# Start of a two-layer encoder kernel: other queues and another order for x, constants and norm means

### What is the reference?

```python
# D_MODEL 1024, two layers, 1024 prompt rows + 32 sample rows, two conditioning vectors c
mod = jax.nn.silu(c) @ w_ada + b_ada                      # w_ada: 1024 x 6144
sh1, sc1, g1, sh2, sc2, g2 = jnp.split(mod[:, None, :], 6, axis=-1)
h = _rmsnorm(x, norm1_g) * (1.0 + sc1) + sh1
proj = h @ w_in                                           # q, k, v, gate of three mixers
...
x = x + g1 * (mix @ w_out)
h = _rmsnorm(x, norm2_g) * (1.0 + sc2) + sh2
x = x + g2 * (jnp.square(jax.nn.relu(h @ w_up)) @ w_down)
```

### Which lines change?

Three things move. First, x is issued before the adaLN weights, parts 0 and 2 by ScalarE and parts 1 and 3 by SP; the constants (9 transfers), the vectors of both layers (12 transfers) and the constant rows are no longer issued by ScalarE but by SP, between the adaLN k blocks. Secondly, TensorE makes the three norm means between k blocks 5 and 6 of adaLN instead of behind block 7. Thirdly, GpSimd begins on the first q weights of a layer (`slot == 4`) only when all 24 items of h are there; the first two raw units come behind all k blocks.

```diff
+    def x_load(e, z):
+        c0 = slice(z * (KB * T // X_PARTS), (z + 1) * (KB * T // X_PARTS))
+        e.dma_start(x[:, c0], I["x"][:, c0]).then_inc(x_in[z], 16)
...
-            for k in range(4):
+            for z in range(1, X_PARTS, 2):
+                x_load(sp, z)
+            for k in range(3):
+                nat_load(k)
+            for dst, name in CONSTS:
+                sp.dma_start(dst, I[name]).then_inc(const_in, 16)
+            for k in range(3, 6):
+                nat_load(k)
+            for li in range(L):
+                for dst, name in LAYER[li]:
+                    sp.dma_start(dst, from_layer(name, li)).then_inc(layer_in, 16)
+            for k in range(6, KB):
                 nat_load(k)
             raw_load(0, 0)
             raw_load(1, 1)
-            for k in range(4, KB):
-                nat_load(k)
+            sp.dma_start(scr_rows, I["c_rows"]).then_inc(rows_in, 16)
             sp.wait_ge(cond_ready, 2)
...
                     if slot == 4:
                         begin(pool, li, RET)
+                        pool.wait_ge(lo_ready, 2 * li * 24 + 24)
...
                 for k in range(KB):
+                    if k == 6:
+                        pe.wait_ge(const_in, 16 * len(CONSTS))
+                        for g in range(GROUPS):
+                            stat(0, g)
                     pe.wait_ge(nat_in[k], 16)
...
-                pe.wait_ge(const_in, 16 * len(CONSTS))
-                for g in range(GROUPS):
-                    stat(0, g)
                 pe.wait_ge(row_kept, 2)
...
-            for z in range(X_PARTS):
-                c0 = slice(z * (KB * T // X_PARTS), (z + 1) * (KB * T // X_PARTS))
-                act.dma_start(x[:, c0], I["x"][:, c0]).then_inc(x_in[z], 16)
-                if z == 0:
-                    act.wait_ge(c_in, 16 * len(FIRST))
-                    A(cond_e[:], cond[:], ACT.Exp, scale=-1.0, bias=zero).then_inc(cond_exp, 1)
-            for dst, name in CONSTS:
-                act.dma_start(dst, I[name]).then_inc(const_in, 16)
-            for li in range(L):
-                for dst, name in LAYER[li]:
-                    act.dma_start(dst, from_layer(name, li)).then_inc(layer_in, 16)
-            act.dma_start(scr_rows, I["c_rows"]).then_inc(rows_in, 16)
+            for z in range(0, X_PARTS, 2):
+                x_load(act, z)
+            act.wait_ge(c_in, 16 * len(FIRST))
+            A(cond_e[:], cond[:], ACT.Exp, scale=-1.0, bias=zero).then_inc(cond_exp, 1)
```

### Where does the old version spend its time?

One profiled execution on the slowest core, in us unless ns is written; L12 is line 12 of the kernel. 1 busy time (PEld: TensorE's weight loads), 2 busy tenths in 40 slices (PEclk: granted clock), 3 DMA queues, 4 the chain that ended last, 5 costly groups with the idle time before them and its releaser, 6 DMA issues.

```text
span 3501.4 us, 49993 instructions
## 1 busy us (share of the span) xinstructions
PE 3312.4 (95%) x19286; PEld 2967.5 (85%) x19286; DVE 1736.1 (50%) x3073; ACT 950.4 (27%) x1698; POOL 875.8 (25%) x478
## 2 busy tenths in 40 slices
PE   6999988799989999999999999989999999999998
PEld 3978887566779999999998788976677899999997
DVE  4735256564467555555583452236544733333335
ACT  3132111475342111111131310137634311111112
POOL 1312213121222223232322113222212222322321
PEclk8999998899999999999999999999999999999999
DMA  5511557633311222222222114672340111111111
GB/s 202 176 34 60 183 185 251 184 72 76 71 43 67 85 78 83 79 72 84 72 72 68 34 55 136 190 209 55 72 92 25 43 37 48 42 48 42 43 47 68
DMA packets 135684, 313.64 MB, mean 90 GB/s; under 512 B 52716, under 2 KB 73524, under 8 KB 132448
## 3 DMA queue, kind: packets, MB, share of 16 engines
q1 hardware_dynamic: 90848, 224.38, 21.5%
q10 hardware_dynamic: 44672, 87.03, 7.6%
HBM read 240.24 MB, written 57.90 MB: 85 GB/s over the span
## 4 chain that ended last, share of the span: by engine, by line
PE 82%; DVE 7%; ACTq 4%; DMA 3%; ACT 2%; issue 2%; SPq 1%; DVEq 0%; POOL 0%; POOLq 0%
PE ps L1346 19%; PE ps L1321 18%; PE ps L1262 9%; PE ps L994 6%; PE ps L1049 4%; PE ps L1239 3%; PE ps L1132 3%; PE ps L1175 3%; PE ps L1195 3%; PE ps L1297 2%; PE ps L976 2%; PE ps L1018 1%; DMA crossed<-straight 1%; DVE act_lo L2357 1%; PE ps L924 1%
## 5 line engine op out<-in xcount | busy, mean ns | idle before, releaser
L747 POOL CAST w_hi<-raw 128x1024 fp32r<-128x1024 f32 x212 | 229.4, 1082 | 2128.5 <-PEq L1352 489.4
L2170 DVE SCALAR_TENSOR_TENSOR x<-ps,mod,x 128x352 f32<-128x352 f32 (+2 forms) x768 | 354.5, 488 | 434.4 <-PE ps L1346 345.6
L750 POOL TENSOR_TENSOR w_lo<-raw,w_hi 128x1024 fp32r<-128x1024 f32 x212 | 528.7, 2494 | 36.7 <-POOL w_hi L747 36.7
L1346 PE MATMUL ps<-act_hi,w_hi 128*128 128x352 f32 x1536 | 500.9, 326 | 8.4 <-DVE act_lo L2357 8.4
L1346 PE MATMUL ps<-act_lo,w_hi 128*128 128x352 f32 x1536 | 497.9, 324 | 0.0
L1346 PE MATMUL ps<-act_hi,w_lo 128*128 128x352 f32 x1536 | 495.4, 323 | 0.0
L1321 PE MATMUL ps<-h_hi,w_hi 128*128 128x352 f32 x1344 | 434.8, 323 | 10.1 <-DVE x L2170 7.7
L1321 PE MATMUL ps<-h_lo,w_hi 128*128 128x352 f32 x1344 | 431.0, 321 | 0.0
L1321 PE MATMUL ps<-h_hi,w_lo 128*128 128x352 f32 x1344 | 431.0, 321 | 0.0
L1812 ACT ACTIVATE relu_b<-ps,consts 128x352 f32<-128x352 f32 x192 | 106.5, 555 | 1140.2 <-PE ps L1321 1120.7
L1262 PE MATMUL ps<-pT,vb 128*128 128x512 f32 (+5 forms) x1080 | 400.1, 460 | 8.5 <-ACT pT L1726 8.5
(11 more groups left out here) (220 smaller groups left out, 6091.0 us busy)
## 6 DMA issues: line engine op xcount, KB each, us to landing
raw<-in_w SPq DMA_DIRECT2D x212, 512.0 KB, 3.6
ada_next<-in_w_ada SPq DMA_DIRECT2D x48, 512.0 KB, 4.2
ada_w<-in_w_ada SPq DMA_DIRECT2D x24, 512.0 KB, 5.8
kb<-scr_k SPq DMA_DIRECT2D x36, 328.0 KB
kb<-scr_k SPq DMA_DIRECT2D x60, 164.0 KB
qb<-scr_q SPq DMA_DIRECT2D x36, 264.0 KB
ada_nat<-in_w_ada_first SPq DMA_DIRECT2D x8, 1024.0 KB, 20.7
qb<-scr_q SPq DMA_DIRECT2D x60, 132.0 KB
```

The costliest lines, as they stand in the source:

```text
L747: pool.tensor_copy(hi, raw[:, uc % 2, 0:width]).then_inc(pool_hi, 1)
L750: pool.tensor_tensor(lo, raw[:, uc % 2, 0:width], hi.bitcast(F32), ALU.subtract).then_inc(w_ready, 1)
L1346: last = mm(ps[:, i % 6, 0:GW], w[:, k * 256 + o * 128:k * 256 + o * 128 + 128], (act_lo if low else act_hi)[:, k * T + g * GW:k * T + (g ...
L2170: last = v.scalar_tensor_tensor(xs, ps[:, bank, a - g * GW:b - g * GW], gs, xs, ALU.mult, ALU.add)
```

### How long did it take before?

| what | value |
|---|---|
| median of 3 runs | 3504.78 us (3503.18 to 3505.64) |
| the profiled execution, its own time | 3503.22 us |
| its span in the trace | 3501.4 us |
| PE busy over the span | 3312.4 us (95%) |
| DVE, ACT, POOL busy | 1736.1, 950.4, 875.8 us |
| chain that ended last, by engine | PE 82%, DVE 7%, ACTq 4%, DMA 3%, ACT 2%, issue 2% |
| DMA queues q1 and q10 | 224.38 MB and 87.03 MB |
| `ada_nat` loads | 8 x 1024 KB, 20.7 us median from issue to landing |
| x loads | 4 x 1056 KB, 12.7 us median |

### Did it help?

New time over old: 0.9951, so close to no change.

| | before | changed |
|---|---|---|
| median | 3505.21 us (6 runs, 3503.18 to 3508.71) | 3489.48 us (6 runs, 3486.92 to 3492.87) |
| ratio to before | | 0.9951, 95% interval 0.9941 to 0.9961 |
| profiled execution, its own time | 3503.22 us | 3488.69 us |
| its span | 3501.4 us | 3486.9 us |
| first product with h starts | 68.42 us | 52.73 us |

The change makes the kernel 15.7 us faster, about 0.5%. The chain of waits of the changed kernel, first 160 us (start us, us, what), answers to the earlier trace rows: ScalarE's sequencer is gone from it, and TensorE's adaLN products (L851) and the means (L864) stand there instead.

What follows compares the result with a forecast made beforehand. The prediction took ScalarE's own sequencer, issuing constants and layer vectors until 38.79 us, to bound the start. It summed 12.6 (adaLN path) + 3 (held split) + 0.5 (clock) = 16 us, so 3489 us, range 3484 to 3496.

Steps and rivals of the forecast that it cites:

- the main mechanism: Start of kernel: ScalarE's sequencer issues constants and layer vectors until 38.79 us; after the change squares begin at about 9 us.
- The path through adaLN: Start of kernel: loads and adaLN become the path, transposes start at about 48.5 us instead of 61.12, 12.6 us gained.
- The held split in layer 0: First products with h: GpSimd's split of the first q weights, put behind h, no longer slows them; about 3 us go.
- just in time: GpSimd before the first product with h: splits of units 0 to 2 come later, to about 48 us.
- In layer 1 I expect nothing over 0.5 us: Layer 1: the change was expected to give no effect over 0.5 us there.
- 0.5 for the clock: Behind the idle time at the start: part of the slow clock should go as well, 0.5 us.
- The way to the other side: SP queue: 21 small transfers delay k blocks and raw units 29 us; first h product near 76, 3512 us; slower 0.03.

### Why the prediction came out right, and where its steps were off

The forecast was 3489 us (3484 to 3496) and the time is 3489.48 us, 15.7 us less than before. The direction, the size and the main mechanism held. One step missed, two of the moves gave nothing measurable, and in layer 0 two sizes were off in ways that cancelled. That the sum met the time to half a microsecond is luck, as the paragraph on the sum shows.

**Main cause: ScalarE no longer issues the small transfers.** The forecast said that ScalarE's own sequencer bounds the start, since it issued constants until 38.79 us and only then squared x. The forecast counted 21 of them; there are 22. With these transfers moved to SP in the old kernel, and the first two weight units put behind the k blocks of adaLN (its eight 1 MB loads and their products), the first product with h came at 55.46 us instead of 68.42 and the kernel took 3492.6 us against 3505.4, a gain of 12.8 us. Up to 2.1 us of it can come from the order of the loads, since TensorE ended the k blocks at 42.4 instead of 44.5 us. With all the rest of the change kept and only these transfers put back on ScalarE it took 3503.2 us; there the squares again began at 36.23 us, and the early place of the means added to the loss. The issuing isn't cheap on SP either: in the changed kernel one of them took 4.31 us, but SP has no arithmetic to do. For DMAs started from several engines the Trainium skill (DMA: Bandwidth & Descriptors, section Issuing engines are not separate DMA queues) says that only the sequencer's time to start them is saved, "which is usually small relative to the DMA itself". Here ScalarE's sequencer spent 28.9 us (9.89 to 38.79) on 22 small transfers, and taking them off it was the main part of the gain; the measurement decides.

**The path through adaLN: right in kind, 1.5 us better in size.** It was forecast that the squares leave the path and the transposes start at 48.5 us. They started at 46.99 us, 14.1 us earlier than before instead of 12.6, since the first k block landed at 13.5 and not at 15.5 us. The squares did not begin at 9 us but at 13.70, when x was there; they had nine us to spare.

**x ahead of the weights and the means between the k blocks: worth nothing measurable.** The forecast had both on the path and didn't ask what each gives. With x back on ScalarE's queue beside the weights the kernel took 3490.1 us and the first product with h started at 52.60 us; with the means behind k block 7 it took 3490.2 us and that product started at 52.77 us; in the changed kernel it is 52.73. Six k blocks were multiplied by 37.23 and by 36.96 us, whichever of x and the weights was issued first. The early means do save 1.1 us up to the transposes, and GpSimd's split of the third weight unit takes it back.

**The held split in layer 0: 3 us forecast.** The held split is GpSimd's split of the first q weights, put off until all of h is made. With it not held but the rest of the change kept, the first product with h came at 55.57 us instead of 52.73: 2.8 us, as forecast. But the forecast also had the splits of units 0 to 2 done "just in time" at 48 us. They ended at 50.32 us, and the tiny `scale_in` of VectorE lasted 1.93 instead of 0.18 us. Because of that, the way from the transposes to the first product took 5.7 us against 7.3 before, so the net gain there is 1.6 us and not 3. Both look like one mechanism: a VectorE operation that reads two SBUF operands beside GpSimd's split doesn't end before GpSimd's instruction. The slow h_lo of the old kernel ended at 68.27 us, 0.38 us behind the subtraction. On the two engines' shared pair of ports the Trainium skill (SBUF — State Buffer, section SBUF: two separate sides) says that it is an exclusive lock for the whole instruction and that the other side fully blocks. The trace agrees: `scale_in` ended at 50.34 us, 0.02 us behind the split. The q split then ended at 86.2 us, 7.0 us before TensorE wanted it, where 6 were forecast.

**The step that failed: "In layer 1 I expect nothing over 0.5 us".** The wait that holds the split is in both layers, and in layer 1 it gives 3.5 us, more than in layer 0. Without the held split one tn and one h_lo there take 1.42 and 2.62 us instead of 0.58 each. The stretch from the last down products of layer 0 to the kept values of layer 1 is 45.4 us in all three kernels that don't hold the split and 41.8 to 42.0 us in all five that do. The held split alone in the old kernel gave 7.0 us (3.9 to 10.2) by the medians; taking it out of the changed kernel cost 3.0 us by the medians and 6.4 by the two places in the traces. The trace of the old kernel shows the slow tn and h_lo of layer 1; the rows that the forecast rests on are all from layer 0.

**Why the sum came out all the same.** Up to the point where layer 0's values are kept, 12.6 us for adaLN, 3 for the held split and 0.5 for the clock were forecast, 16.1 together. The two traces have 14.1, 1.6 and 1.0 us, 16.7 together: the 207 products behind the start of h took 38.12 us instead of 39.11, with a mean granted clock of 0.95 instead of 0.93. With the 3.5 us of layer 1 there would be about 20, and single moves say the same: 12.8 for the transfers and 7.0 for the held split, 19.8 together. The lead was 18.3 us at the start of layer 1, and 14.5 at its end. About 4.4 us were given back in the second half of retention in layer 0, where the granted clock was 0.94 instead of 0.98 and then 0.96 instead of 0.98; 2.5 us of lead came back up to the down products of layer 0's MLP, which no run explains. Early in layer 1's attention TensorE waited 1.7 us instead of 0.4 us for a transfer of q, the clock fell to 0.89 in the next ten us where it had been 1.00, and about 4 us went. In five of eight traces, the one with only the means put back among them, the retention stretch ran at the higher clock, so this isn't shown to be an effect of the change. The forecast had none of these losses in it; in the traces they come to 5.7 us together and outweigh the 3.5 us of layer 1 that it left out. Between 15.7 us in the medians and 19.8 by parts the gap is within the intervals (the two parts' alone are 9 us and 6 us wide) and its cause is open.

**The way to the other side** was that the small transfers would hold up the k blocks and raw units on the one SP queue by 29 us. Its price was 76 us for the first product with h, 23 us behind the forecast's own 52.8 (68.42 less 12.6 and 3) and not 29, so that sum doesn't come out of its own terms. It didn't happen: issuing kept SP's sequencer busy until 31.0 us, but TensorE ran through all k blocks without a wait for a load from 13.63 us on. The raw units did come later. GpSimd began on the first at 38.99 us instead of 22.48, and that puts the end of its third split at 50.32 us. No run puts them back ahead of the last k blocks, so whether that gives anything is open.

### What carries over to other kernels?

Give transfers to an engine that computes nothing at that time; behind megabytes of loads the issue of one small transfer can hold the issuing engine for microseconds, here 28.9 us for 22 of them. Before crediting a reordering, ask which of the converging paths ends last after it: here adaLN with its transposes ended at 48.2 us and the third weight split at 50.3 us, so x ahead of the weights and the early means had nothing left to give. A wait added in a loop over layers is read in every layer, not only in the first.

### What did the runs show of the hardware?

- Issuing a small transfer took about 0.45 us for the first five to seven behind the loads and up to 6.86 us for later ones; in the kernel before, the last ten took 0.34 to 0.71 us again. The same vector took 6.86 us for layer 0 and 0.70 us for layer 1. It was so too when most of the megabytes ahead had been issued by another engine: 27.6 us for 22 transfers on ScalarE with half of x ahead of them on its own queue, the other half and the weights on SP's.
- Four VectorE operations beside a GpSimd cast or subtraction of the weights ended 0.02 to 0.39 us behind it: a tn in 1.42 instead of 0.58 us, two h_lo in 2.62 and 2.66 instead of 0.58 us, `scale_in` in 1.93 instead of 0.18 us. The addition ahead of `scale_in`, which reads PSUM, ran beside the same subtraction in its usual 0.19 us.
- With x beside the weights, or x first and then the weights, the first square began at 13.59 and 13.70 us and the sixth k block was multiplied within 0.3 us of the same time.
- The same stretch of retention had a mean granted clock of 0.93 to 0.94 or of 0.98 in different traces, worth about 3 us of 3490, as much as the smaller parts of this change.
